# Recurrence nonlinearities by tangent, two steps between ScalarE and VectorE, and an earlier mask product

**Trace summary.** The page is one execution under the profiler, slowest core; times in us unless marked ns, Lnnn a source line. Parts: engine busy times, 40 slices in busy tenths (PEclk is TensorE's granted clock), DMA queues, the critical chain, the costliest instruction groups (busy, mean ns, idle before and its releaser), DMA issues. The chain is left out here.

```text
span 2498.3 us, 39073 instructions
## 1 busy us (share of the span) xinstructions
PE 2321.0 (93%) x14855; PEld 2132.4 (85%) x14855; DVE 1287.7 (52%) x2359; ACT 805.1 (32%) x1531; POOL 786.0 (31%) x563
## 2 busy tenths in 40 slices
PE   7999877889999979989985989999999999999999
PEld 7997547778888878979974757799999999999999
DVE  6466012525436366465544421385476666666666
ACT  5222012234243363463443300243332222222222
POOL 2212102112211101101004022033466666666665
PEclk9998698999999989999977999999999999999999
DMA  5324506225424121121106344443211111111112
GB/s 177 108 102 136 160 29 187 70 57 196 145 59 135 52 90 55 47 71 43 31 6 188 93 134 154 145 171 118 85 34 52 52 49 47 50 51 51 51 52 102
DMA packets 135432, 226.95 MB, mean 91 GB/s; under 512 B 30842, under 2 KB 93178, under 8 KB 134652
## 3 DMA queue, kind: packets, MB, share of 16 engines
q1 hardware_dynamic: 117596, 190.98, 24.5%
q0 software_dynamic: 5664, 21.79, 2.6%
q10 hardware_dynamic: 12000, 11.80, 1.6%
HBM read 176.80 MB, written 55.08 MB: 93 GB/s over the span
## 5 line engine op out<-in xcount | busy, mean ns | idle before, releaser
L1129 PE MATMUL att_facc<-h_hi,att_w_hi 128*128 128x344 f32 x960 | 337.1, 351 | 57.6 <-DVE att_zf L1309 44.6
L1129 PE MATMUL att_facc<-h_lo,att_w_hi 128*128 128x344 f32 x960 | 314.6, 328 | 0.0
L1129 PE MATMUL att_facc<-h_hi,att_w_lo 128*128 128x344 f32 x960 | 314.5, 328 | 0.0
L1024 POOL TENSOR_TENSOR att_w_lo<-att_raw,att_w_hi 128x1024 fp32r<-128x1024 f32 x40 | 97.9, 2449 | 558.7 <-ACT att_w_hi L1162 558.7
L1167 ACT ACTIVATE att_pr<-att_S,att_nmx 128x63 f32<-128x63 f32 (+8 forms) x192 | 109.8, 572 | 469.0 <-DVE att_nmx L1328 468.7
L1129 PEld LDWEIGHTS att_facc<-h_hi,att_w_hi 128*128 128x128 f32 x960 | 187.7, 196 | 72.2 <-DVE att_zf L1309 42.2
L1309 DVE TENSOR_TENSOR att_zf<-att_facc,h_rstd 128x344 f32<-128x344 f32 x120 | 61.8, 515 | 293.3 <-PE att_facc L1129 292.9
L1129 PEld LDWEIGHTS att_facc<-h_lo,att_w_hi 128*128 128x128 f32 x960 | 187.7, 196 | 8.1 <-issue 7.7
L1129 PEld LDWEIGHTS att_facc<-h_hi,att_w_lo 128*128 128x128 f32 x960 | 187.4, 195 | 0.0
L2515 POOL TENSOR_TENSOR up_w_lo<-up_raw,up_w_hi 128x512 fp32r<-128x512 f32 x112 | 159.8, 1440 | 36.1 <-ACT up_w_hi L2365 34.8
L2901 DVE TENSOR_TENSOR up_z<-tl_bank,up_z 128x688 f32<-128x688 f32 x176 | 153.8, 874 | 24.6 <-PE tl_bank L2754 4.9
(11 more groups left out here) (446 smaller groups left out, 5809.2 us busy)
## 6 DMA issues: line engine op xcount, KB each, us to landing
up_raw<-in_w_ff SPq DMA_DIRECT2D x66, 512.0 KB, 3.6
z<-att_zf SPq DMA_DIRECT2D x120, 172.0 KB, 4.1
att_raw<-in_w_in SPq DMA_DIRECT2D x40, 512.0 KB, 4.1
tl_tmp<-z SPq DMA_DIRECT2D x24, 516.0 KB, 5.8
fr_raw<-in_w_in SPq DMA_DIRECT2D x14, 512.0 KB, 5.2
zn<-fr_x SPq DMA_DIRECT2D x10, 516.0 KB, 2.9
fr_x<-in_xT SPq DMA_DIRECT2D x8, 644.0 KB, 9.8
up_raw<-in_w_up ACTq DMA_DIRECT2D x10, 512.0 KB, 3.8
```

The lines of the kernel that those rows point to most:

```text
L1024: pool.tensor_tensor(w_lo[:, u % 2], raw[:, u % 2], w_hi[:, u % 2].bitcast(F32), ALU.subtract).then_inc(f_lo, 1)
L1129: mm = pe.matmul(facc[:, 0:CW], w[:, u % 2, k, :], h[:, k, c * CW:(c + 1) * CW], start=(x == 0), stop=(x == 23))
```

**Starting point.**

- median of 3 runs: 2503.57 us (2501.74 to 2508.98)
- profiled execution: 2500.09 us, span 2498.3 us
- TensorE busy: 2321.0 us (93%)
- VectorE busy: 1287.7 us (52%)
- ScalarE busy: 805.1 us (32%)
- attention stage, first to last copy of a transpose: 421.1 to 1317.7 us
- first and last block's sigmoids: from 551.7 and 1060.7 us
- ScalarE table loads in the stage, 1283 ns each: 13 at the exponential (L1167), 4 each at sigmoid (L1206), root (L1222), gelu (L1225)
- longest of the eight waits for the mask product: 5.5 us

**Task.**

```python
xc = conv_b + sum(xp[:, k:k + T] * conv_w[k])              # four taps
r = sigmoid(xr @ w_lru_a + b_lru_a)
i = sigmoid(xr @ w_lru_i + b_lru_i)
log_a = -8.0 * r * softplus(-lru_lambda)
a = exp(log_a)
b = sqrt(-expm1(2.0 * log_a)) * (i * xc)
h = associative_scan(a, b)                                  # h_t = a_t * h_(t-1) + b_t
o_lru = h * gelu(gate)

def masked_softmax(logits, mask):
    z = exp(z - max(z)) * mask
    return z / maximum(sum(z), 1e-30)
```

**Patch.** The sigmoid is written as (1 + tanh(x/2)) / 2, with the halves put into the biases, the decay rates (-4 for -8), the root (scale 0.25) and the last product. The gelu, one ScalarE instruction before, becomes a square, a VectorE pass, a tangent and another VectorE pass for each half. VectorE takes up each result two steps after ScalarE's step for it. The first block still starts at the same step; a block now lasts 19 steps behind SIG in place of 15, and the next may start at SIG + 15 in place of SIG + 10. The mask product of the first query tile (qt == 0) moves to the head of VectorE's step.

```diff
-        free = SIG[n] + 10
-        assert unit_at[4 * n + 3] + 4 <= SIG[n] + 8
+        free = SIG[n] + 15
+        assert unit_at[4 * n + 3] + 4 <= SIG[n] + 10
...
-    END = SIG[-1] + 15
+    END = SIG[-1] + 19
...
-                if m == 8:
+                if m == 10:
                     for u in (4 * n + 2, 4 * n + 3):
                         unit_stored(u)
                     sp.wait_ge(b_done, 2 * n + 2)
                     sp.dma_start(e_[:], d["z"][U_LG + 2 * n:U_LG + 2 * n + 2].rearrange("a p n -> p a n")).then_inc(lg_in, 16)
...
                 if m == 0:
                     act.wait_ge(ge_done, 9 * n + 9)
-                    for x in range(4):
-                        bias = L_BA if x < 2 else L_BI
-                        ins = act.activation(ri[:, x], ri[:, x], ACT.Sigmoid, bias=par[:, 2 * n + x % 2, bias:bias + 1])
-                    ins.then_inc(sg_done, 1)
...
+                if m in (0, 1):
+                    done, bias = ((sr_done, L_BA), (sg_done, L_BI))[m]
+                    for t in range(2):
+                        x = 2 * m + t
+                        act.activation(ri[:, x], ri[:, x], ACT.Tanh, bias=par[:, 2 * n + t, bias:bias + 1], scale=0.5).then_inc(done, 1)
...
+                if m == 2:
+                    act.wait_ge(cv_out, 48 * (n + 1))
+                    if n:
+                        act.wait_ge(y_done, 2 * n)
+                    decay(0)
+                    carry(0)
+                if m == 3:
+                    squared(0)
+                    decay(1)
+                if m == 4:
+                    carry(1)
+                    squared(1)
+                if m == 6:
                     act.wait_ge(th_done, 2 * n + 2)
-                    act.activation(e_[:], e_[:], ACT.Sqrt).then_inc(rt_done, 1)
-                if m == 10:
+                    act.activation(e_[:], e_[:], ACT.Sqrt, scale=0.25).then_inc(rt_done, 1)
+                if m in (11, 12):
+                    t = m - 11
                     act.wait_ge(lg_in, 16 * (n + 1))
-                    act.activation(e_[:], e_[:], ACT.Gelu_apprx_tanh).then_inc(gl_done, 1)
+                    act.wait_ge(u_done, 2 * n + t + 1)
+                    act.activation(xc[:, t], e_[:, t], ACT.Square).then_inc(gq_done, 1)
+                if m in (13, 14):
+                    t = m - 13
+                    act.wait_ge(gw_done, 2 * n + t + 1)
+                    act.activation(xc[:, t], xc[:, t], ACT.Tanh, scale=GC * GA).then_inc(gt_done, 1)
...
+            def masked(J):
+                _, qt, _, (_, br) = at(J)
+                if br == "cmp" and qt == 0:
+                    pm = pr[:, J % 2, 0:NCMP]
+                    dve.wait_ge(s_exp, J + 1)
+                    dve.tensor_tensor(pm, pm, cmask[:], ALU.mult).then_inc(s_pm, 1)
...
-                if m in (1, 2):
-                    t = m - 1
-                    dve.wait_ge(sg_done, n + 1)
-                    dve.tensor_tensor(ig[:, t], ig[:, t], xc[:, t], ALU.mult).then_inc(u_done, 1)
                 if m in (3, 4):
                     t = m - 3
+                    dve.wait_ge(sg_done, 2 * n + t + 1)
+                    dve.scalar_tensor_tensor(ig[:, t], ig[:, t], 1.0, xc[:, t], ALU.add, ALU.mult).then_inc(u_done, 1)
...
-                if m in (11, 12):
-                    t = m - 11
-                    dve.wait_ge(gl_done, n + 1)
+                if m in (13, 14):
+                    t = m - 13
+                    dve.wait_ge(gq_done, 2 * n + t + 1)
+                    dve.scalar_tensor_tensor(xc[:, t], xc[:, t], 1.0 / GA, e_[:, t], ALU.add, ALU.mult).then_inc(gw_done, 1)
+                if m in (15, 16):
+                    t = m - 15
+                    dve.wait_ge(gt_done, 2 * n + t + 1)
+                    dve.scalar_tensor_tensor(e_[:, t], xc[:, t], 1.0, e_[:, t], ALU.add, ALU.mult).then_inc(gg_done, 1)
+                    dve.wait_ge(gg_done, 2 * n + t + 1)
                     dve.wait_ge(sc_done, 2 * n + t + 1)
-                    dve.tensor_tensor(ig[:, t], r[:, t], e_[:, t], ALU.mult).then_inc(y_done, 1)
+                    dve.scalar_tensor_tensor(ig[:, t], e_[:, t], 0.5, r[:, t], ALU.mult, ALU.mult).then_inc(y_done, 1)
...
             for J in range(LAST):
+                if 1 <= J <= NST:
+                    masked(J - 1)
                 for g in range(3 * NU):
                     if chunk_at[g] + 1 == J and J:
                         evict(g)
```

More of the change, by code:

```diff
@@ L770, in attention_and_recurrence @@
     PRE = 24
+    GC, GA = math.sqrt(2 / math.pi), 0.044715
     TICKS = ((4,),) * 3 + ((2, 2, 2, 1, 1) * 4 + (2,) * 4,) * (QT - 3)
@@ L885, in attention_and_recurrence @@
                              "lg_in", "gl_done", "y_done", "y_out"))
+        sr_done, et_done, gq_done, gw_done, gt_done, gg_done = (
+            sem(x) for x in ("sr_done", "et_done", "gq_done", "gw_done", "gt_done", "gg_done"))
         c_out = per["soft"][30]
@@ L956, in recurrence @@
                     sp.dma_start(e_[:], d["z"][U_LG + 2 * n:U_LG + 2 * n + 2].rearrange("a p n -> p a n")).then_inc(lg_in, 16)
-                if m == 13:
+                if m == 17:
                     sp.wait_ge(y_done, 2 * n + 2)
@@ L1203, in recurrence @@
                     act.wait_ge(ge_done, 9 * n + 9)
-                    for x in range(4):
-                        bias = L_BA if x < 2 else L_BI
-                        ins = act.activation(ri[:, x], ri[:, x], ACT.Sigmoid, bias=par[:, 2 * n + x % 2, bias:bias + 1])
-                    ins.then_inc(sg_done, 1)
-                if m in (1, 2):
-                    t = m - 1
[L1210 to L1217, removed]
+                    act.wait_ge(lam_done, 2)
@@ new lines, in recurrence, with decay @@
+                if m in (0, 1):
[3 more added lines that the diff above has]
+                        act.activation(ri[:, x], ri[:, x], ACT.Tanh, bias=par[:, 2 * n + t, bias:bias + 1], scale=0.5).then_inc(done, 1)
+                def decay(t):
+                    c = 2 * n + t
+                    act.wait_ge(sr_done, c + 1)
+                    act.activation(e_[:, t], r[:, t], ACT.Tanh, scale=lam[:, 7, c:c + 1], bias=lam[:, 7, c:c + 1]).then_inc(et_done, 1)
@@ L1218, in recurrence, with carry, squared @@
+                def carry(t):
+                    c = 2 * n + t
+                    act.activation(a[:, t], r[:, t], ACT.Exp, scale=lam[:, 6, c:c + 1], bias=lam[:, 6, c:c + 1]).then_inc(ea_done, 1)
+                def squared(t):
                     act.wait_ge(ea_done, 2 * n + t + 1)
+                    act.wait_ge(et_done, 2 * n + t + 1)
                     act.activation(r[:, t], a[:, t], ACT.Square).then_inc(a2_done, 1)
-                if m == 5:
+                if m == 2:
[4 more added lines that the diff above has]
+                    carry(0)
@@ L1287, in decay_begin @@
                 dve.tensor_scalar(lam[:, 2], lam[:, 0], 0.0, None, ALU.max).then_inc(lam_done, 1)
+                lam_chain(dve.tensor_scalar(par[:, :, L_BA:L_BI + 1], par[:, :, L_BA:L_BI + 1], 0.5, None, ALU.mult))
             def decay_rates():
@@ L1300, in decay_rates @@
                 lam_chain(dve.scalar_tensor_tensor(lam[:, 6], lam[:, 6], 2.0, lam[:, 2], ALU.mult, ALU.add))
-                lam_chain(dve.tensor_scalar(lam[:, 6], lam[:, 6], -8.0, None, ALU.mult))
+                lam_chain(dve.tensor_scalar(lam[:, 6], lam[:, 6], -4.0, None, ALU.mult))
                 dve.tensor_scalar(lam[:, 7], lam[:, 6], -1.0, None, ALU.mult).then_inc(lam_done, 1)
@@ L1335, in coefficient @@
                 if br == "cmp" and qt == 0:
-                    pm = pr[:, J % 2, 0:NCMP]
-                    dve.tensor_tensor(pm, pm, cmask[:], ALU.mult).then_inc(s_pm, 1)
                     dve.wait_ge(s_pm, J // 3 + 1)
-                    chain(dve.tensor_reduce(v, pm, AX, ALU.add))
+                    chain(dve.tensor_reduce(v, pr[:, J % 2, 0:NCMP], AX, ALU.add))
                     chain(dve.tensor_scalar(v, v, 1e-30, None, ALU.max))
@@ L1362, in convolve @@
                         dve.wait_ge(gm_done, 9 * n)
+                        dve.wait_ge(gg_done, 2 * n)
                 yp, ys = xc[:, t, 0:NP_], xc[:, t, NP_:T]
@@ L1377, in recurrence @@
                     convolve(n, k - 2)
-                if m in (1, 2):
-                    t = m - 1
-                    dve.wait_ge(sg_done, n + 1)
-                    dve.tensor_tensor(ig[:, t], ig[:, t], xc[:, t], ALU.mult).then_inc(u_done, 1)
                 if m in (3, 4):
                     t = m - 3
+                    dve.wait_ge(sg_done, 2 * n + t + 1)
+                    dve.scalar_tensor_tensor(ig[:, t], ig[:, t], 1.0, xc[:, t], ALU.add, ALU.mult).then_inc(u_done, 1)
+                if m in (5, 6):
+                    t = m - 5
                     dve.wait_ge(a2_done, 2 * n + t + 1)
                     dve.scalar_tensor_tensor(e_[:, t], r[:, t], 1.0, e_[:, t], ALU.add, ALU.mult).then_inc(th_done, 1)
-                if m in (6, 7):
-                    t = m - 6
```

(6 more changed lines are left out.)

**Forecast.** The prediction took TensorE to set the attention stage's pace, idling at the mask product and four recurrence blocks. It summed 34 us from blocks plus 13 from the mask product, less 3 for tighter steps: 44 us, giving 2460 us (2428 to 2488).

**After the run.** Change in run time: -2.2%.

The changed kernel takes 2450.37 us (median of 4 runs, 2447.13 to 2452.53) against 2506.28 us for the kernel before in the same comparison: a ratio of 0.9777, 95% interval 0.9756 to 0.9799, or 56 us less. The profiled executions are 50.0 us apart (spans of 2498.3 and 2448.3 us), because the one of before was some 6 us under its median.

The account below looks back on a forecast made before the run.

Parts of the forecast that it names:

- TensorE sets the pace and idles where VectorE holds the filler's accumulator: Attention stage: TensorE limits; evictions behind VectorE's 23.9 and 17.5 us waits for sigmoids and gelu hold it 44.6 us.
- Sixteen table loads and the bursts go, and this helps: ScalarE, recurrence blocks: 16 of 25 loads of 1.28 us go and bursts spread, helping end most of VectorE's waits.
- The mask product's own place costs 15.8 us, of which 13 would go: First query tile: eight transposes waited 15.8 us behind the product's late place in VectorE's step; 13 us gained.
- About 14 us a block, 56 us for four, of which 60%, 34 us, would come: Four recurrence blocks: TensorE's idling and lowered clock cost about 14 us each, 56 us in all; 34 us gained.
- Tighter steps would cost 3 us: Steps with a scan or two VectorE passes remain tight, taking 3 us off the gain.
- The other side: 20 us of new VectorE passes hold TensorE longer: New passes ahead of evictions hold TensorE longer than removed waits did, clock falling: about 2515 us; chance of slower 0.04.

**Why the prediction was right, and what it mis-sized.**

The forecast was 2460 us, 44 us less than before: 34 us from the recurrence blocks, 13 from the mask product, less 3 for tighter steps. Measured were 2450.37 us, 56 us less. The main cause of the 56 us is that VectorE no longer meets ScalarE in the recurrence, since it takes up results two steps later. Putting VectorE one step closer again at four places, with all else of the changed kernel kept, took 2485.11 us, some 35 us more. With the sigmoid, gelu and all 25 table loads left in and only the distance, the blocks' places and the mask product changed, the kernel was already 44 us faster than before (ratio 0.9826, 0.9797 to 0.9854), 8 of which the mask product brings alone. The blocks' places were not tried alone.

- *TensorE sets the pace and idles where VectorE holds the filler's accumulator.* Right. VectorE's waits for ScalarE in the recurrence were 59 us before and 3 us after; TensorE's waits for the eviction, from the first block on, fell from 32.6 to 1.4 us. (The prediction put all 44.6 us of these waits to the blocks; 12 us of them lay ahead of the first block.) With one step of distance VectorE waited 54 us, and TensorE 34.5 us for the eviction in the whole stage against 15.5 us.
- *Sixteen table loads and the bursts go, and this helps.* A smaller share, and not the way the prediction put it: VectorE's waits ended without it. The root shows it best: its four table loads stayed, and VectorE's waits for it fell from 15.4 us, which the prediction did not list beside those for the sigmoids and the gelu, to 2.9 us. The kernel that kept the loads and bursts, without the new VectorE passes, was about 12 us slower than the changed one by the two ratios (0.9826 and 0.9777), whose intervals touch; TensorE waited 35.4 us for copied transposes in it against 28.9 us. The Trainium skill, page "ScalarE: Activation LUTs", section "Table sets: the hidden batching unit", lists tanh in the set of exp and gives sigmoid and sqrt sets with other anchors; the trace agrees: no load stands at a tangent's line, and the loads at the sigmoid (4) and the gelu (4) are gone, with 8 of the 13 at the exponential.
- *The mask product's own place costs 15.8 us, of which 13 would go.* Too much. One of its eight waits, 5.5 us, stood behind the first block's sigmoids: VectorE had waited 5.86 us for them and so came late to the product. Moving the product alone brought 8 us (0.9969, 0.9954 to 0.9984), about 10 us by the first block's start.
- *About 14 us a block, 56 us for four, of which 60%, 34 us, would come.* The sum was too low and its spread over the blocks was wrong. From the first block's start to the end of the attention steps the profile is 43 us shorter: 27 us of idle time, 16 us of shorter busy time for the same 4,495 matmuls. All of it came up to step 99, with the first three blocks but for the last passes of the third (406 to 362 us); from step 100 on, with the last block, the time stayed (353 and 354 us), since the wait for copied transposes there rose from 16.4 to 23.7 us while the one for the eviction fell from 7.0 to 0.9 us. The first block's steps went from 80 to 67 us and were then full (66.6 of 67 us busy at a clock of 1.00). The term that was sized too small is the clock: the prediction had read 21.1 us of idling and 7.2 us for the clock in the first and last block's stretches, so some 9 of its 34 us were the clock's, and 16 came. In the kernel before, the filler's matmuls behind a 5.50 us wait started 0.29 us apart in place of 0.16 us, so that wait cost more than its own length. At one step's distance this counted for more than the waits: of 37 us lost against the changed kernel, 17 were idle and 20 were busy time.
- *Tighter steps would cost 3 us.* The wait for copied transposes rose by 9 us, 19.8 to 28.9 us. Of that wait 19.6 us lie in the last 200 us of attention, where 13.7 us lay before; the last block now falls there, 15 steps later, among longer steps with less filler. That the later place did this was read from the traces only; the place alone wasn't tried.
- *The other side: 20 us of new VectorE passes hold TensorE longer.* They came (VectorE's busy time rose by 21.3 us, to 1309.0 us) and cost next to nothing that shows: in the attention steps TensorE waited 6.8 us for evictions with them, and 5.8 us in the kernel that kept the gelu in one instruction. A pass that finds its operand ready took 1.23 us of an engine with time to spare; the wait of 5.86 us ahead of an eviction and the mask product left TensorE idle for 5.50 us.

The two misses, 13 for about 8 to 10 us and 34 less 3 for 43 us, went opposite ways, and the forecast of 2460 us for a measured 2450 us owes something to that.

**What to carry to other kernels.**

Count the distance between two engines in the order of instructions, not in steps of the loop: if ScalarE does the next step's exponential before this step's side work, a consumer one step behind is right at its heels, and here only two steps behind was it clear (54 us of waits against 3). Work added to an engine that isn't the limit was cheap here, its operands being ready, and a wait on that engine was dear, since something that the limiting engine needed stood behind it. The name on a wait is the last releaser's; look at what that instruction was itself held by before its whole time is booked as a gain.

**What the runs showed of the hardware.**

TensorE's clock brought 16 of the 43 us gained from the first block on (an estimate from the clocks, which are rounded to hundredths, says the same: 0.04 x 759 less 0.02 x 716 us is 16 us). It rose where the waits for the eviction went: in steps 23 to 99, from the first block's start, it went from 0.95 to 1.00, with these waits down from 25.6 to 0.4 us; from step 100 on it was 0.96 in both kernels. It also differs between executions of the same order: over 13 executions of the kernel before, the clock of the whole was 0.952 to 0.961, and the slowest of them (2512.24 us) had the lowest, the fastest (2498.39 us) the highest; the changed kernel's four had 0.965 or 0.966. With the mask product alone moved, the order behind step 23 was that of the kernel before, yet 4,496 matmuls took 712.7 us at a mean clock of 0.94 there, against 702.2 us for 4,495 at 0.96 before. The Trainium skill, page "TensorE: Matmul & The Clock Gate", section "Part 1: The HAM clock gate (the "warmup" mystery)", says that the clock has two levels, 1.2 and 2.4 GHz, and that activity of the engine releases the higher one. The traces agree: matmuls of 344 columns started 0.29 us apart after the 5.50 us of idling, at a granted clock of 0.50 (561.1 to 563.4 us), and 0.16 us apart before it.

A table load cost ScalarE 1.28 us and no more: one ended at 552.97 us and the first sigmoid began at 552.98 us; the sigmoids ended at 557.27 us and the load for the exponential began at 557.29 us. The Trainium skill, page "ScalarE: Activation LUTs", section "What ACT_TABLE_LOAD costs", gives 1283 ns for the load and about 1380 ns more for a drain; the first the trace agrees with, the second it does not show here, and the measurement decides.
